# The last two experts of a mixture of experts added on chip, with the rows of the second norm loaded early

### What does this kernel compute?

```python
D_MODEL, SEQ, N_GROUPS, EXPERTS_PER_GROUP, EXPERT_FF, TOP_K_EXPERTS = 1024, 512, 4, 8, 256, 2
# combine[n, g, e]: the weight of token n for expert e of group g, nonzero for two experts
for g in range(N_GROUPS):
    hg = silu(einsum('nd,edf->nef', xf, w_gate[g])) * einsum('nd,edf->nef', xf, w_up[g])
    y = y + einsum('nef,efd->nd', hg * combine[:, g, :, None], w_down[g])
h = _layernorm(ALPHA * h + y, ln2_g, ln2_b)
```

### What does the change do?

The results of experts 30 and 31 stay on chip. VectorE builds, after expert 4, one-hot matrices that carry the weights of the pairs (`late_slots`), TensorE turns them after expert 5, and at the end multiplies them with the two results, K = 64 rows at a time (`late_rows`), for all four tiles, onto the residual in PSUM. The pair rows are read back as soon as expert 29 is stored. Since no one writes the rows of experts 30 and 31 any more, `pair_rows` is zeroed by 16 stores of 256 KB among the weight chunks 6 to 21. The gain and bias of the second norm are loaded as single rows before expert 4's down weights and spread over the partitions by TensorE (`spread_row`), where before each was loaded as 128 copies behind the last weights. The residual of tile 0 is put into PSUM after expert 5, the others at the end. The end (`tail`) moves into the branch that is taken when there are no extra blocks. GpSimd's addition of epsilon goes to VectorE, and a multiplication by D ** -0.5 falls away.

The diff, cut:

```diff
             for c in range(2, 23):
                 chunk(c)
+                i = c - 6
+                if i == 0:
+                    sp.wait_ge(pool_step, 3)
+                if 0 <= i < PAIRS // CAP:
+                    sp.dma_start(y_dram[P * i:P * (i + 1), :], no_rows).then_inc(pairs_zeroed, 16)
...
+            for rows, row in ((ln2g, ln2_g), (ln2b, ln2_b)):
+                sp.dma_start(rows[0:1, :], row[0:1, :]).then_inc(ln2_landed, 16)
             down(4, 4)
...
-            sp.dma_start(ln2g, ln2_g[0].partition_broadcast(P)).then_inc(ln2_landed, 16)
-            sp.dma_start(ln2b, ln2_b[0].partition_broadcast(P)).then_inc(ln2_landed, 16)
...
             for p in range(2):
-                sp.wait_ge(y_stored[p], 16 * NE // 2)
+                sp.wait_ge(y_stored[p], 16 * LATE // 2)
...
-            for b in range(NE // EXS * EXS, NE):
-                scatter(b, b)
...
-            pe.wait_ge(ah_ready, TT)
-            pe.wait_ge(y_copied, NE + 1)
-            for t in range(2, TT):
+            def h1_rows(t):
                 for half in range(2):
                     q = slice(CAP * half, CAP * half + CAP)
                     to = psum[:, SUM_BANK[t] + half, :].rearrange("p (q h j) -> p q h j", h=2, j=DT // 2)
...
+            def late_rows(t, i, last):
                 for half in range(2):
-                    ins = nc.tensor.matmul(psum[:, SUM_BANK[t] + half, :], ident[:, :],
-                                           yk[t][0][:, 512 * half:512 * half + 512], start=False, stop=True)
-                ins.then_inc(summed, 1)
+                    r = slice(CAP * half, CAP * half + CAP)
+                    ins = nc.tensor.matmul(psum[:, SUM_BANK[t] + half, :], late_selT[r, i, t, :], y_late[i][r, :],
+                                           start=False, stop=last)
+                return ins
+            def spread_row(rows):
+                for half in range(2):
+                    ins = nc.tensor.matmul(psum[:, 6 + half, :], ones[0:1, :], rows[0:1, 512 * half:512 * half + 512],
+                                           start=True, stop=True)
+                ins.then_inc(side_done, 1)
             def after(b):
+                if b == 1:
+                    pe.wait_ge(ln2_landed, 32)
+                    spread_row(ln2g)
+                if b == 2:
+                    pe.wait_ge(side_copied, 1)
+                    spread_row(ln2b)
...
+                if b == EXS - 1:
+                    pe.wait_ge(sel_ready, PEX * TT + N_LATE * TT)
+                    for i in range(N_LATE):
+                        for t in range(TT):
+                            ins = nc.tensor.transpose(psum[:, 6 + i, t * P:(t + 1) * P], late_sel[:, i, t, :], ident[:, :])
+                    ins.then_inc(side_done, 1)
+                    pe.wait_ge(ah_ready, 1)
+                    pe.wait_ge(side_copied, 3)
+                    h1_rows(0)
+            def tail():
+                pe.wait_ge(ah_ready, TT)
+                for t in range(TT):
+                    if t:
+                        h1_rows(t)
+                    for i in range(N_LATE):
+                        pe.wait_ge(y_copied, LATE + i + 2)
+                        ins = late_rows(t, i, t < TT // 2 and i == N_LATE - 1)
+                    if t >= TT // 2:
+                        pe.wait_ge(y0_scaled, t - TT // 2 + 1)
+                        for half in range(2):
+                            ins = nc.tensor.matmul(psum[:, SUM_BANK[t] + half, :], ident[:, :],
+                                                   yk[t][0][:, 512 * half:512 * half + 512], start=False, stop=True)
+                    ins.then_inc(summed, 1)
...
+                nc.scalar.activation(y_late[b - LATE] if late else y_sb[s % 2], psum[:, 4 + s % 2, :], ACT.Copy
+                                     ).then_inc(y_copied, 1)
...
+            def late_slots():
...
+                for i in range(N_LATE):
+                    for t in range(TT):
+                        V.tensor_scalar(late_sel[:, i, t, :].rearrange("p (h s) -> p h s", h=2),
+                                        col_s[:, :].unsqueeze(1).to_broadcast([P, 2, CAP]), late_codes[i][:, t:t + 1],
+                                        late_combs[i][:, t:t + 1], ALU.is_equal, ALU.mult).then_inc(sel_ready, 1)
...
+                        sums = psum[:, SUM_BANK[t]:SUM_BANK[t] + 2, :].rearrange("p b c -> p (b c)")
+                        rows = yk[t][t >= TT // 2]
+                        dve.wait_ge(summed, t + 1)
+                        if t < TT // 2:
+                            dve.wait_ge(yk_landed[t][0], 32)
+                            step(V.scalar_tensor_tensor(rows, rows, comb[:, 0, t:t + 1], sums, ALU.mult, ALU.add))
```

More of the change, by code:

```diff
@@ L111 @@
 LAST = (NE - 1) % EXS
+N_LATE = 2
+SIDE_AT = (1, 2, EXS - 1)
+LATE = NE - N_LATE
 AHEAD = PEX + XGS
@@ L262, in build @@
                    [view(ex_off[3] + D * t, D) for t in range(TT)]]
-        centred = [view(ex_off[4] + D * t, D) for t in range(TT)]
-        yk = [[view(2 * D + D * (2 * t + k), D) for k in range(2)] for t in range(TT)]
+        centred = [view(ex_off[5] + D * t, D) for t in range(TT)]
+        assert ex_off[4] == ex_off[2] + EXW
+        yk = [[view(ex_off[2] + D * (2 * t + k), D) for k in range(2)] for t in range(TT)]
         ident = sb("ident", [P, P])
@@ L315, in build @@
         sel_code = sb("sel_code", [P, TT, PEX])
+        late_sel = view(r_qb, N_LATE, TT, 2 * CAP)
+        late_selT = view(r_qb + D + D // 2 * XGS, N_LATE, TT, P)
+        no_rows = view(r_zero, D // 2)
+        y_late = [view(r_qb + D // 2 * i, D // 2) for i in range(N_LATE)]
+        late_codes = [strip[:, 128 + TT * i:128 + TT * i + TT] for i in range(N_LATE)]
+        late_combs = [strip[:, 136 + TT * i:136 + TT * i + TT] for i in range(N_LATE)]
+        late_part = [strip[:, 144 + 8 * i:152 + 8 * i].rearrange("p (k t) -> p k t", k=N_TOP) for i in range(2)]
         full_cmp = small(3840, NE, MORE)
@@ L340, in build @@
         psum = ctx.enter_context(nc.psum_tensor("psum", [P, 8, 512], F32))
-        x_landed = [[sem(f"x_landed{h}{t}") for t in range(TT)] for h in range(2)]
+        x_landed = [[sem(f"x_then_yk_landed{h}{t}") for t in range(TT)] for h in range(2)]
         w0_landed, w0_high = [sem(f"w0_landed{h}") for h in range(2)], sem("w0_high")
@@ L395, in build @@
         y_stored = [sem(f"y_stored{i}") for i in range(2)]
-        yk_landed = [[sem(f"yk_landed{i}{k}") for k in range(2)] for i in range(TT)]
+        yk_landed = [[x_landed[k][i] for k in range(2)] for i in range(TT)]
+        side_done, side_copied, pairs_zeroed = sem("side_done"), sem("side_copied"), sem("pairs_zeroed")
         scaled2_ready, y0_scaled, summed = sem("scaled2_ready"), sem("y0_scaled"), sem("summed")
@@ L402, in build @@
         CONSTS, SMALLS = 14, 9
-        SUM_BANK = [None, 0, 2, 6]
+        SUM_BANK = [6, 0, 2, 4]
         class Steps:
@@ L456, in unit_wait, with blocks @@
                 eng.wait_ge(unit_copied, before[-1] + 1)
-        def blocks(eng, finish, start=None, between=None, unrolled=0, after=None, ahead=None, behind=None, first=None,
-                   alone=None):
+        def blocks(eng, finish, start=None, between=None, unrolled=0, after=None, ahead=None, behind=None, tail=None, first=None,
+                   alone=None, over=None):
             if start:
@@ L483, in blocks @@
             n_over = eng.value_load(over_i[0:1, MAX_OVER:MAX_OVER + 1], min_val=0, max_val=MAX_OVER - 1)
-            with eng.If(n_over > 0):
+            with eng.If(n_over <= 0):
+                tail()
+            with eng.Else():
                 if ahead:
@@ L490, in blocks @@
                             (first or start)(i * EXS + s, i, s)
-                        (alone or finish)(i * EXS + s, i, s)
+                        (over or alone or finish)(i * EXS + s, i, s)
                 if behind:
                     behind()
+                tail()
         block = ctx.enter_context(nc.Block())
@@ L556, in _ @@
             sp.wait_ge(o_copied, len(ITEMS) // 2)
+            sp.wait_ge(pairs_zeroed, 16 * PAIRS // CAP)
             for h in range(2):
@@ L625, in _ @@
                 for p in range(2):
-                    sp.wait_ge(y_stored[p], 16 * NBLK // 2)
+                    sp.wait_ge(y_stored[p], 16 * (NBLK - N_LATE) // 2)
             for p in range(2):
-                sp.wait_ge(y_stored[p], 16 * NE // 2)
+                sp.wait_ge(y_stored[p], 16 * LATE // 2)
             y_rows = y_dram.rearrange("(k n h) c -> k n (h c)", k=N_TOP, h=2)
@@ L702, in _ @@
                                       ).then_inc(sinks_ready, 1)
+            nc.gpsimd.memset(no_rows, 0.0).then_inc(pool_step, 1)
             for c in range(2, len(CHUNKS)):
@@ L734, in gather, with scatter @@
                                         bounds_check=2 * T - 1, oob_is_err=False).then_inc(xg_landed[s], 16)
-            def scatter(b, s):
+            def scatter(b, s, idx_left_out=0):
```

(136 more changed lines are left out.)

### What did one profiled run look like?

One profiled execution on the slowest core, in us unless ns is written; L12 is line 12 of the kernel. 1 busy time (PEld: TensorE's weight loads), 2 busy tenths in 40 slices (PEclk: granted clock), 3 DMA queues, 4 the chain that ended last, 5 costly groups with the idle time before them and its releaser, 6 DMA issues.

```text
span 772.9 us, 11900 instructions
## 1 busy us (share of the span) xinstructions
PE 723.8 (94%) x4320; PEld 502.4 (65%) x4320; DVE 373.9 (48%) x984; ACT 297.1 (38%) x606; POOL 258.3 (33%) x315
## 2 busy tenths in 40 slices
PE   8999999999999999999999999999999999888842
PEld 6875886777777777776888777655555554444420
DVE  2436998878677766747221246646311111111137
ACT  4446325777556565557321041123322221212113
POOL 4721542222223322226794000023333333322313
PEclk9999999999999999999999999999999999999996
DMA  8421231111111211114633393599999999999964
GB/s 230 154 64 35 76 110 55 55 56 55 56 55 56 73 54 41 52 56 164 218 109 101 123 419 120 205 402 415 416 416 417 417 416 417 419 416 418 413 244 161
DMA packets 58322, 158.09 MB, mean 205 GB/s; under 512 B 8506, under 2 KB 37186, under 8 KB 46240
## 3 DMA queue, kind: packets, MB, share of 16 engines
q1 hardware_dynamic: 53072, 149.15, 50.9%
q0 software_dynamic: 5200, 8.28, 2.9%
HBM read 153.60 MB, written 12.58 MB: 215 GB/s over the span
## 4 chain that ended last, share of the span: by engine, by line
PE 81%; DMA 10%; DVE 4%; ACT 2%; SPq 2%; issue 1%; POOL 0%; POOLq 0%; DVEq 0%; ACTq 0%
PE psum L865 36%; PE psum L1170 11%; DMA arena<-in_w_up_dram 8%; PE psum L1186 6%; PE psum L852 4%; PE psum L940 4%; PE psum L998 2%; PE psum L976 2%; PE psum L1072 2%; PE psum L846 2%; PE psum L992 2%; PE psum L798 1%; PE psum L910 1%; PE psum L1152 1%; DMA arena<-pair_rows 1%; DVE arena L1602 1%
## 5 line engine op out<-in xcount | busy, mean ns | idle before, releaser
L865 PE MATMUL psum<-arena,arena 128*128 128x512 f32 (+1 forms) x1296 | 316.9, 395 | 2.4 <-DVE arena L1602 1.3
L865 PEld LDWEIGHTS psum<-arena,arena 128*128 128x128 f32 x1296 | 235.3, 188 | 63.3 <-issue 15.4
L665 POOL TENSOR_TENSOR arena<-arena,arena 128x256 fp32r<-128x256 f32 (+1 forms) x139 | 145.0, 1078 | 237.3 <-ACT arena L1240 237.3
L1170 PE MATMUL psum<-arena,gate_a_T 128*64 128x256 f32 x1024 | 123.6, 384 | 13.6 <-DMA arena<-in_w_up_dram 13.4
L1170 PEld LDWEIGHTS psum<-arena,gate_a_T 128*64 128x64 f32 x1024 | 70.8, 137 | 63.1 <-issue 34.1
L1833 DVE COPY gate_a_T<-psum 128x128 f32<-128x128 f32 x32 | 9.3, 292 | 116.4 <-PE psum L1152 116.4
L1240 ACT ACTIVATE arena<-arena 128x2048 fp32r<-128x2048 f32 x27 | 51.5, 1908 | 36.6 <-DMA arena<-in_w_branch_b_dram 25.8
L1340 ACT ACTIVATE arena<-psum 128x1024 f32<-128x1024 f32 (+3 forms) x48 | 37.1, 773 | 69.6 <-PE psum L976 50.4
L1330 ACT ACTIVATE arena<-arena,negm 128x193 f32<-128x193 f32 (+5 forms) x128 | 62.4, 492 | 3.6 <-DVE negm L1572 3.6
L1186 PE MATMUL psum<-arena,gate_a_T 128*64 128x512 f32 x256 | 62.0, 605 | 0.4 <-DVE gate_a_T L1833 0.4
L1436 ACT ACTIVATE gate_a_T<-psum 64x256 f32<-64x256 f32 x32 | 12.1, 377 | 120.5 <-PE psum L1170 120.5
(11 more groups left out here) (240 smaller groups left out, 858.2 us busy)
## 6 DMA issues: line engine op xcount, KB each, us to landing
arena<-in_w_down_dram SPq DMA_DIRECT2D x32, 1024.0 KB, 25.7
arena<-in_w_gate_dram SPq DMA_DIRECT2D x31, 1024.0 KB, 21.5
arena<-in_w_up_dram SPq DMA_DIRECT2D x31, 1024.0 KB, 25.8
arena<-in_w_in_dram SPq DMA_DIRECT2D x19, 1024.0 KB, 5.2
arena<-in_w_branch_a_dram SPq DMA_DIRECT2D x4, 1024.0 KB, 5.2
arena<-in_w_branch_b_dram SPq DMA_DIRECT2D x4, 1024.0 KB, 5.2
arena<-in_w_out_dram SPq DMA_DIRECT2D x4, 1024.0 KB, 8.6
arena<-pair_rows SPq DMA_DIRECT2D x8, 512.0 KB, 8.1
```

Of the source, the lines that this page charges most:

```text
L665: nc.gpsimd.tensor_tensor(lo[:, k], raw[:, k], hi[:, k], ALU.subtract).then_inc(w_split, DT // n)
L865: ins = nc.tensor.matmul(ps[:, columns(kind)], wp[:, k, col:col + P], xp[:, k, columns(kind)], start=k == 0 and p == 0, stop=k == DT - 1 a ...
L1170: ins = nc.tensor.matmul(psum[CAP * g:CAP * g + CAP, 2 + s % 2, 0:FF], xgT[s % 2][:, k % 4, k // 4, :], ex_gu[slot][:, g, k, :], start=k = ...
```

### How fast was the old version?

| what | us |
|---|---|
| median of 3 executions | 775.2 (774.04 to 775.58) |
| the profiled execution | 774.68 |
| its span in the profile | 772.9 |
| TensorE busy | 723.8 (94%) |
| VectorE busy | 373.9 (48%) |
| ScalarE busy | 297.1 (38%) |
| GpSimd busy | 258.3 (33%) |

### Did it help?

The edit saved 0.88% of the run time.

The changed kernel takes 768.13 us (median of 6 executions, 766.65 to 770.23) against 775.23 us before on the same chips: a ratio of 0.9912, 95% interval 0.9894 to 0.993. The profiled execution took 767.58 us, its span is 765.8 us (before 774.68 and 772.9).

A forecast was written before the change was run, and what follows sets the result against it. DMA engines bound the kernel while experts run, so gain comes only behind the last: TensorE from 742.4 to 759.3, then VectorE 6.9 us to 766.2, not 768.8. That is 2.6 us off: 772.6 us, 769.5 to 776.5 (8 in 10).

The forecast's parts named there:

- The step that failed: Behind the last expert, TensorE's end was taken to begin at the old 742.4 us, the branch still standing ahead of it.
- The rest of the sum: Behind TensorE's start, tiles cost 1.9, 3.8, 5.6 and 5.6 us, last sum at 759.3; then VectorE 6.9 us to 766.2.
- The forecast gain: At the kernel's end, VectorE's last instruction would end at 766.2 instead of 768.8 us: 2.6 us off.
- The read-back: Pair-row loads start when expert 29 is stored, some 7 us sooner, and should have landed when the sums need them.
- the sum by TensorE alone: Behind the last expert, TensorE's tile sums take the place of store and read-back on the path, ready at 759.3.
- The forecast's strongest rival: 64-row products in the end do not overlap: each tile about 1.8 us more, about 779 us; slower overall given 0.22.
- TensorE's extra work after experts 1, 2 and 5: During the experts, some 7 us of added TensorE work should vanish, as weight loads land 28.2 us after issue.
- The zeroing of the pair rows: The zeroing falls where the DMA engines are mostly idle, so it should cost nothing.

### Why was the prediction wrong in its size?

**The main cause.** The kernel gains 7.1 us in the main because the results of the last two experts no longer pass through DRAM: the read-back of the pair rows starts 6.6 us sooner (736.48 instead of 743.06 us; 1.0 of it because the experts ended sooner in that execution), and from its issue to the end the kernel takes about as long as before (29.3 and 29.8 us). With experts 30 and 31 stored and read back again, and all other parts kept, the kernel took 773.13 us: 5.0 of the 7.1 us were gone. With nothing changed but the read-back held back by 2.4 us, it took 2.3 us more (770.44 us); held to 744.6 us, the whole gain was gone (777.41 us). The way from issue to end is no constant: it took 28.0 us in the trace with the experts stored again, and 31.0 and 31.1 us in the two with the read-back held back, where TensorE's clock fell behind its wait for the rows. The gain has a second condition: TensorE has to go on to the sums at once. With the jump over the extra blocks put back on TensorE alone the kernel took 774.36 us, which cannot be told from the 775.23 before.

**The step that failed.** The forecast let TensorE's end begin at the old 742.4 us, "since the branch still stands ahead of it". The branch still stands there, but turned round: the common case falls through, where before it jumped over the code of the extra blocks. TensorE's first one-hot product began at 738.12. Of these 4.3 us, 3.3 are the gap between expert 31's last product and the first one behind it (739.20 to 742.39 before, none after), and 1.0 is that the experts ended sooner in this trace, which is within the 2.0 us by which that point varies between the traces. The profile before had shown the gap: 3.19 us with the releaser "issue", that is, with nothing waited for. It was read as a fixed cost; it was the cost of a taken jump, and the diff removed it: with the jump put back on TensorE alone, a gap marked "issue" stood there again, 4.97 us long. (With the two experts stored again TensorE still fell through, and waited 0.78 us there for the copy of expert 31; in the change it multiplies with expert 30's result in that time.) The rest of the sum held: from the first one-hot product to the last sum 17.4 us (738.12 to 755.56), forecast 16.9; from there to the end of VectorE's last instruction 6.3 us, forecast 6.9. The forecast gain was 4.5 us short: 3.3 are the jump, and 1.0 is the execution's earlier end of the experts.

**The read-back.** The forecast left it out of the sum, since the loads "should have landed when the sums need them". They start about as much sooner as forecast (6.6 us, some 7 were said), but they have not landed: ScalarE waited 2.41 us for tile 2's first row, and TensorE 0.23 us for that row once scaled. TensorE and the read-back arrive within 0.3 us of one another. That is why either one, when delayed, moves the end, and why the sum by TensorE alone, had its start been right, would have come out near the truth: by luck, since the sum left the read-back out.

**Overlap of the 64-row products.** The forecast's strongest rival, that the two halves of a 64-row product do not overlap and the kernel takes about 779 us, did not come about: eight records of 512 columns on 64 rows took 1.99 us where 1.94 were forecast, so the two halves do overlap.

**TensorE's extra work after experts 1, 2 and 5** was forecast to vanish behind the weight queue, and it did. It was 9 us rather than 7: the twelfth refill of a gate weight is issued at 597.30 instead of 588.50 us. But the last down weight is issued at 711.0 instead of 711.6 us, and TensorE's wait for up weights in the whole kernel falls from 13.4 to 5.1 us: the queue covered the delay and the waits took it up. The zeroing of the pair rows left no mark either; the first expert weights behind the stores of h1 are issued at 491.6 us, before at 492.1.

**A miss on the way.** Before the run, the jump alone was priced at 3.0 us. It cost 6.2 at the medians, 7.0 in the trace (from the end of expert 31's last product to the last sum 24.4 us instead of 17.4): the jump's wait grew to 4.97 us, and behind it TensorE ran at the half clock, which stretched the first 16 records by 2.3 us. With the read-back held behind the jump the wait was 2.69 us and the clock stayed full in it, so it is the read-back's own traffic that stretches the jump, as far as one trace of each shows. An early read-back and a jump on TensorE therefore work against each other; the change would have measured as nothing had it moved the experts and left TensorE's branch as it was.

**Left open.** The smaller parts of the change together keep some 2 us (773.13 against 775.26 us, ratio 0.9979, 0.9959 to 0.9998). The early loading of the norm's rows is worth 1.2 us at the medians, not told apart from none. Which other part holds the rest was not tried. Why the experts ended 1.0 us sooner in the one trace of the change stays open too.

### What carries over to other kernels?

Where a small last share of the data goes through a store and a read-back, keep that share on chip and start the read-back behind the rest: what counts is when the read-back can begin, as long as the engine that goes on without it is not later still. A gap marked "issue" ahead of the first instruction behind a branch is a price, not a law: let the common case fall through, above all on the engine that has to go on at once. And where two paths end within 0.3 us of one another, price both, because the change is worth only what the later one lets through.

### What did the runs show of the hardware?

Each figure here is from one trace. At a taken jump over a long body TensorE waited 2.69 us with the DMA engines quiet (share 0.01 to 0.04), 3.19 us before the change (share 0.06 to 0.35 from 738 to 742 us), and 4.97 us with the read-back running (share 0.94 to 1.00); falling through the same branch cost no time that the trace shows. The Trainium skill, "Runtime: NRT & Kernel Launch", section "Instruction fetch mechanics", says that a taken branch whose target lies outside the pages held has to wait for a DMA fetch of that page; the growth with DMA traffic agrees, and so does an instruction queue: in each of the three traces with the jump, q8 moved one packet of 0.02 MB between the start of expert 31's last product and the first one behind the jump, and none in the 5.7 to 7 us from that product on in the five traces without it. That TensorE waited for this packet the traces don't show. The Trainium skill, "Advanced Engine Details and Errata", section "Control Flow Timing", gives about 108 ns for a compare and branch; the waits measured here are some 25 to 46 times that, so that figure does not cover a jump like this one.

TensorE's granted clock stayed at 1.00 through the wait of 2.69 us and fell to 0.50 in the one of 4.97 us; at that level, 1.2 instead of 2.4 GHz, the first eight one-hot records took 3.79 us instead of 1.99. The length of a wait alone does not tell what the clock will do: with the read-back held until expert 31 was copied, TensorE waited 2.62 us for a pair row, and behind that wait its granted clock fell to 0.50 all the same.
